# The layer norm's subtraction in the even mixers: from VectorE to GpSimd

**Profiler page.** One profiled execution on the slowest core, in us unless ns is written; L12 is line 12 of the kernel. 1 busy time (PEld: TensorE's weight loads), 2 busy tenths in 40 slices (PEclk: granted clock), 3 DMA queues, 4 the chain that ended last, 5 costly groups with the idle time before them and its releaser, 6 DMA issues.

```text
span 3351.6 us, 49519 instructions; the slowest of 8 cores (3344.9 to 3351.6 us)
## 1 busy us (share of the span) xinstructions
PE 3074.3 (92%) x18048; PEld 1638.7 (49%) x18048; DVE 1371.1 (41%) x2435; ACT 1104.3 (33%) x1913; POOL 177.5 (5%) x388
## 2 busy tenths in 40 slices
PE   0698999899999899999997799998999999998997
PEld 0365665456656466645664344443444444443443
DVE  0347422754134653176412355316531455226522
ACT  0426321553132442065311435215521334133421
POOL 0000010100000001010000000001000000001000
PEclk9999999999999999999998899999999999999999
DMA  9345785538722177542435223444343315443441
GB/s 166 66 70 96 124 135 83 91 59 148 128 56 42 27 131 134 101 87 40 76 71 121 67 38 73 76 73 91 63 76 69 53 32 97 76 82 57 82 76 57
DMA packets 54267, 275.87 MB, mean 82 GB/s; under 512 B 7824, under 2 KB 17424, under 8 KB 24848
## 3 DMA queue, kind: packets, MB, share of 16 engines
q0 software_dynamic: 34752, 241.65, 42.2%
q1 hardware_dynamic: 19280, 31.05, 3.2%
HBM read 502.52 MB, written 13.24 MB: 154 GB/s over the span
## 4 chain that ended last, share of the span: by engine, by line
PE 80%; DVE 7%; ACT 5%; issue 3%; another core or an unknown queue 2%; DMA 1%; DVEq 0%; POOL 0%; ACTq 0%; SPq 0%; POOLq 0%
PE ps L364 70%; PE ps L401 6%; PE ps L338 2%; DVE tmpn L822 1%; ACT h L605 1%; PE ps L349 1%; ACT vnb L714 1%; ACT vraw L724 1%; DVE vraw L1034 1%; DVE x L849 1%; DMA y_b<-x 1%; ACT L594 0%; DVE acc L926 0%; PE ps L398 0%
## 5 line engine op out<-in xcount | busy, mean ns | idle before, releaser
L364 PE MATMUL ps<-h,ring 128*128 128x384 bf16 (+1 forms) x7360 | 1391.9, 349 | 37.5 <-DVE C L1053 17.1
L364 PEld LDWEIGHTS ps<-h,ring 128*128 128x128 bf16 x7360 | 717.3, 98 | 670.6 <-issue 61.8
L364 PE MATMUL ps<-fbuf,wide 128*128 128x384 bf16 (+1 forms) x5120 | 965.9, 347 | 0.1
L364 PEld LDWEIGHTS ps<-fbuf,wide 128*128 128x128 bf16 x5120 | 499.4, 98 | 439.1 <-issue 1.9
L1091 DVE TENSOR_TENSOR fbuf<-tmpw 128x384 bf16<-128x384 f32 (+1 forms) x640 | 396.1, 623 | 518.8 <-ACT tmpw L754 518.8
L589 ACT ACTIVATE sq<-x 128x384 bf16<-128x384 f32 (+1 forms) x360 | 199.3, 563 | 1088.0 <-DVE x L849 979.6
L754 ACT ACTIVATE tmpw<-ps 128x384 f32<-128x384 f32 (+1 forms) x640 | 339.1, 533 | 559.3 <-PE ps L364 557.7
L849 DVE SCALAR_TENSOR_TENSOR x<-ps,modsP,x 128x256 f32<-128x256 f32 (+2 forms) x320 | 203.6, 641 | 682.2 <-PE ps L364 682.1
L822 DVE SCALAR_TENSOR_TENSOR tmpn<-x,modsP,rs 128x512 f32<-128x512 f32 (+2 forms) x320 | 191.8, 640 | 158.0 <-ACT rs L597 135.8
L338 PE MATMUL ps<-sq,onesM 128*128 128x384 bf16 (+1 forms) x360 | 130.4, 368 | 136.2 <-ACT sq L589 136.2
L401 PE MATMUL ps<-aext,dg 128*128 128x384 bf16 (+2 forms) x1240 | 217.9, 336 | 0.0
(11 more groups left out here) (106 smaller groups left out, 1352.5 us busy)
## 6 DMA issues: line engine op xcount, KB each, us to landing
ring<-w_ff POOLq DMA_DIRECT2D x64, 1024.0 KB, 9.3
wide<-w_ff POOLq DMA_DIRECT2D x64, 1024.0 KB, 8.4
ring<-w_ada POOLq DMA_DIRECT2D x48, 1024.0 KB, 11.1
ring<-w_even POOLq DMA_DIRECT2D x28, 1024.0 KB, 9.6
ring<-w_odd POOLq DMA_DIRECT2D x24, 1024.0 KB, 9.3
x<-x_b SPq DMA_DIRECT2D x3, 1536.0 KB, 78.6
y_b<-x SPq DMA_DIRECT2D x3, 1536.0 KB, 14.0
x<-x_b SPq DMA_DIRECT2D x2, 2048.0 KB, 14.3
```

Of the source, the lines that this page charges most:

```text
L364: mm = pe.matmul(t[:, 0:n], wt[:, k, oc * 128:(oc + 1) * 128], src[:, k, o:o + n], start=(k == 0), stop=(k == nk - 1))
```

**Timings so far.**

| | before |
|---|---|
| time, three runs, us | 3350.3, 3824.44, 3515.98 (median 3515.98) |
| the profiled execution's own time, us | 3353.17 |
| its span, slowest core, us | 3351.6 |
| busy: PE, DVE, ACT, POOL | 92%, 41%, 33%, 5% |
| chain that ended last | PE 80%, DVE 7%, ACT 5%, issue 3% |
| granted TensorE clock, mean of the eight cores | 0.977 to 0.980 |

**Reference program.**

```python
def layernorm(x, g, b):
    mu = jnp.mean(x, axis=-1, keepdims=True)
    var = jnp.mean(jnp.square(x - mu), axis=-1, keepdims=True)
    return (x - mu) * lax.rsqrt(var + EPS) * g + b

def even_mixer(h, hist_a, hist_b, w_in, conv_a_w, conv_a_b, ln_a_g, ln_a_b, conv_b_w, w_out):
    a_val, a_gate, b_x, b_b, b_c = jnp.split(h @ w_in, ...)       # 5 x 512 columns
    a = a_val * jax.nn.sigmoid(a_gate)
    a = causal_dwconv(concatenate([hist_a, a]), conv_a_w) + conv_a_b       # 31 taps
    a = jax.nn.silu(layernorm(a, ln_a_g, ln_a_b))
    b = b_b * causal_dwconv(concatenate([hist_b, b_c * b_x]), conv_b_w)    # 3 taps
    return concatenate([a, b]) @ w_out, ...

for l in range(4):
    x = x + g1 * (even_mixer if l % 2 == 0 else odd_mixer)(modulate(rmsnorm(x), sh1, sc1))
    x = x + g2 * (square(relu(modulate(rmsnorm(x), sh2, sc2) @ w_ff1[l])) @ w_ff2[l])
```

**Modification.** For every even pass, `centre` subtracts the mean on GpSimd, as soon as a segment's mean and its `acc` are there; VectorE's `ln_apply` keeps the multiplication, and waits for each subtraction. `centre` stands in GpSimd's program ahead of the weight load that waits for the last group of the input projection's weights (`eb` 2).

```diff
         def ln_apply(b, l, s):
             o, n = span(b, s)
-            for j in range(4):
-                op = dve.tensor_tensor(out=acc[:, j, o:o + n], in0=acc[:, j, o:o + n], in1=mean[:, o:o + n],
-                                       op=ALU.subtract)
-            op.then_inc(*inc("lnd", b, l, s))
-            dve.wait_ge(*at("lnd", b, l, s))
             dve.wait_ge(*at("rstd", b, l, s))
             for j in range(4):
+                dve.wait_ge(*at("lnd", b, l, s, j))
                 dve.tensor_tensor(out=acc[:, j, o:o + n], in0=acc[:, j, o:o + n], in1=rstd[:, o:o + n],
                                   op=ALU.mult).then_inc(*inc("lnt", b, l, s, j))
...
+        def centre(b, l):
+            for s in segs(b):
+                o, n = span(b, s)
+                pool.wait_ge(*at("mean", b, l, s))
+                pool.wait_ge(*at("acc", b, l, s, 3))
+                for j in range(4):
+                    pool.tensor_tensor(out=acc[:, j, o:o + n], in0=acc[:, j, o:o + n], in1=mean[:, o:o + n],
+                                       op=ALU.subtract).then_inc(*inc("lnd", b, l, s, j))
...
+            if W[i - NB][0] == "eb" and W[i - NB][3] == 2:
+                centre(*W[i - NB][1:3])
             load(i)
```

**Predicted.** The prediction took TensorE to bound the kernel (92% busy). It summed 2 x 1 us in block 1 and 2 x (1 + 3.9) us in block 0, about 12 us of 3350, to 3338 us, range 3322 to 3364.

**Effect.** Change in run time: -0.2%.

| | before | after |
|---|---|---|
| time, median of 16 runs each, us | 3351.49 | 3344.32 |
| ratio after / before, 95% interval | | 0.998 [0.9971, 0.9989] |
| the profiled execution's own time, us | 3353.17 | 3343.85 |
| its span, slowest core, us | 3351.6 | 3341.9 |
| VectorE busy, us (instructions) | 1371.1 (2435) | 1370.5 (2395) |

What follows compares the result with a forecast made beforehand.

Steps and rivals of the forecast that it cites:

- TensorE waits for VectorE where the change acts: End of the even mixers' passes: TensorE idles 4.84 us (block 1) or 2.19 us (block 0) before the projection, then 5.11 us.
- Ahead of the projection about 1 us of the saving arrives in each pass: Before the output projection: only segment 0's subtractions count, and about 1 us of block 1's 2.48 us gets past ScalarE's chain.
- In block 0 the 3.9 us of segments 1 and 2 come out of the second wait nearly whole: Block 0's output projection: subtractions of segments 1 and 2 stand right ahead of the 5.11 us wait; removing them saves 3.9 us.
- About 1 us for each GpSimd subtraction, ready as VectorE gets there: GpSimd in even passes: about 1 us per subtraction, 4 us for segment 0, from a 1,024-element select's 1.10 us.
- the strongest way to the other side: Even passes: GpSimd needs some 3 us per subtraction or slows VectorE; segments and weight load come late, about 3385 us.

**Why the prediction was right on the place and wrong on the size.**

**The main cause of the outcome.** Moving the subtraction took 12.4 us out of the four output projections (161.4 to 149.0 us), but added 4.3 us to the stretches ahead of them (84.5 to 88.8 us), because a GpSimd subtraction and a VectorE instruction that reads two SBUF operands, or copies from SBUF to SBUF, don't run side by side. What remains is close to the measured gain of about 7 us, 0.2% (ratio 0.998 [0.9971, 0.9989]).

**"TensorE waits for VectorE where the change acts": right.** What changed lies around the two waits that were named, before the output projection and, in block 0, inside it.

**"Ahead of the projection about 1 us of the saving arrives in each pass": wrong, the step that failed.** The stretch from the means to the projection grew by 0.74, 0.88, 1.36 and 1.37 us. The reasoning, that ScalarE's chain lets only a part of the saving through, was sound for VectorE's program by itself: with the subtraction left out on both engines the stretch shrank by 0.74, 0.47, 1.06 and 1.06 us, 3.3 us where 4 were forecast. What the sum put at nothing is the time that VectorE's other instructions lose to GpSimd. That price is 7.7 us over the four passes: the stretches come to 88.8 us with the subtraction on GpSimd and to 81.1 us with it left out. Moving costs VectorE nearly all that it frees: 40 subtractions, 21.6 us, went, and its busy time fell from 1371.1 to 1370.5 us. Four 512-column multiplications took 5.87 us instead of 2.50, a tap of the short convolution 1.57 instead of 0.75, a two-column copy 1.23 instead of 0.16.

**Which of these collisions counts.** Not so much the multiplications as the tap and the copy just ahead of the variance: with GpSimd subtracting for segment 0 alone, so that the multiplications ran at full rate, the stretch in block 1 was still 21.4 us (20.5 before); with the same work begun only after the variance, it was 20.0 us. Variance, `rstd` and ScalarE's Silu follow one another, so a delay of 1.9 us ahead of the variance outweighed the 1.07 us that ScalarE had waited before, and its Silu came 0.85 us later into the stretch. The rest of the fourth pass's 1.37 us, 0.53 us, comes with the subtractions of the other segment. That contention is by instruction and not by data is shown by the kernel that kept VectorE's program and gave GpSimd subtractions on unrelated tiles: the tap and the copy took the same 1.57 and 1.23 us, and the kernel was 0.6% slower (1.006 [1.0036, 1.0084]).

The Trainium skill, page "SBUF — State Buffer", section "Who interferes with whom", says that a VectorE instruction with two SBUF inputs contends with a GpSimd instruction that reads SBUF, that copies in a two-port mode do too, that the one which starts first holds the port until it ends, and that one with at most one SBUF input (outside those modes) doesn't contend. The traces agree where they can show it: the tap, with two SBUF inputs, went from 0.75 to 1.57 us, the copy from 0.16 to 1.23 us, and the variance's instruction, with one operand in PSUM, stayed at 0.69 us. That the copy runs in a two-port mode, and that it is GpSimd's reads and not its writes that count, no run here shows.

**"In block 0 the 3.9 us of segments 1 and 2 come out of the second wait nearly whole": right, and more.** The second wait, inside the projection until the residuals begin, fell from 5.11 to 1.39 us on core 3 in the first pass. Each projection of block 0 lost 5.4 to 5.7 us. On core 3 TensorE's idle time in the first fell by 3.7 us, and its busy time at equal work by 1.7 us: the mean granted clock rose from 0.93 to 0.96, less time was spent at 1.2 GHz. The forecast had no term for the clock. In block 1, for which it had nothing, the projections won 0.5 and 0.7 us, and that isn't saved work: in the fourth pass on core 5 the granted clock rose from 0.92 to 0.95 in the projection and fell from 0.95 to 0.92 in the longer stretch ahead, so more of the slow time went by while TensorE waited.

**Partly luck.** The time came within some 6 us of the forecast 3338 us in part because two misses of opposite sign half cancelled: the stretches ahead of the projections were 8.3 us worse than forecast (4.3 us more, not 4 less), the projections 4.6 us better (12.4 us, not 7.8).

**"About 1 us for each GpSimd subtraction, ready as VectorE gets there": right in effect.** They took 0.99 us (384 columns) where VectorE left them alone and 1.24 us on average, 1.67 us on average for 512 columns, and the data were always there first. The estimate asked only whether GpSimd is in time, and not what its being at work costs VectorE. The forecast did name that VectorE may be slowed, as the strongest way to the other side, with late segments and 3385 us, which its range left out; it happened in every pass, without late segments and at 7.7 us.

The weight loads behind the subtractions kept their pace: the one behind the fourth pass's waited for TensorE to release the buffer, not for GpSimd's arithmetic, and came 16.25 us after the first matmul of the means, as before (16.24).

**What to carry to other kernels.**

Before handing elementwise work from VectorE to GpSimd, list what VectorE does in the same microseconds: instructions with two SBUF operands and SBUF copies alternated with it here, those with an operand in PSUM didn't (the variance's kept its 0.69 us). Count the gain only where VectorE's remaining work is of the second kind, or where the chain that ends last is elsewhere by then. If the work must go over, its start can be chosen: with segment 0 alone on GpSimd, a wait that held it back past the critical VectorE instructions shortened the stretches by 5.4 us against the early start. The projections behind gave 2.2 us of that back, and a gain in the kernel's time isn't shown.

**What the runs showed of the hardware.**

- A copy of two columns takes 0.16 us alone and up to 1.23 us beside GpSimd, whose subtractions of 512 columns took 1.27 to 1.79 us each: tiny VectorE instructions pay as well.
- The delay goes both ways. A GpSimd subtraction of 384 columns took 988 ns at least and about 1.31 us where VectorE's instructions came between. Over all forty of both shapes, from the tile view of `acc` after the change (count, min/median/max ns, forms):

```profile
L1184 POOL TENSOR_TENSOR acc<-acc,mean x40: 988/1314/1787, 254.2 to 2721.2; 128x384 f32<-128x384 f32 x24, 128x512 f32<-128x512 f32 x16
L928 DVE TENSOR_TENSOR acc<-acc,rstd x40: 549/686/1758, 261.8 to 2731.3; 128x384 f32<-128x384 f32 x24, 128x512 f32<-128x512 f32 x16
```

- Alone, GpSimd needs 0.99 us for what VectorE did in 0.55 us, a ratio of 1.8. The Trainium skill, page "GPSIMD Engine Reference", section "3.1 Elementwise — side-by-side cycle accounting", gives 1.96 for 2,048 columns; the trace is close to it.
- With the shorter wait came more TensorE clock: in the first pass's projection the granted clock was 0.87 to 0.93 on the eight cores before and 0.96 to 1.00 after. On core 3 the busy time fell by 1.7 us at equal work, beside 3.7 us of idle time; eight matmuls took 2.77 us behind a wait of 5.11 us and 1.46 us behind one of 1.39 us.
